# Six batches of modulation products, and half of the position bias on GpSimd

### What does this kernel compute?

```python
cond = jax.nn.silu(c)
for l in range(DEPTH):
    mod = cond @ w_ada[l] + b_ada[l]                     # (1, 6144)
    sh_a, sc_a, gt_a, sh_f, sc_f, gt_f = jnp.split(mod[:, None, :], 6, axis=-1)
    h = rms_norm(x, g_attn[l]) * (1.0 + sc_a) + sh_a
    x = x + (1.0 + gt_a) * token_mixer(h, positions, l, ...)
    h = rms_norm(x, g_ffn[l]) * (1.0 + sc_f) + sh_f
    y = swiglu(h, ...) if l == 0 else moe_ffn(h, ...)
    x = x + (1.0 + gt_f) * y
return rms_norm(x, g_final)

# in differential attention, the same bias in both layers:
dist = positions[:, q0:q1, None] - positions[:, None, :q1]
bias = jnp.transpose(rel_bias[rel_bucket(dist)], (0, 3, 1, 2))   # 32 buckets, 4 heads
logits = jnp.einsum('bqhmd,bkhmd->bhmqk', qb, kp) * scale + bias[:, :, None]
```

### What was edited?

The 24 modulation groups become six batches of 2048 columns, three in each layer. A unit now holds 128 rows of `w_ada` by 2048 columns; its four matmuls write the four column groups of the bank, and eight units accumulate one batch. ScalarE copies the bank once for a batch. One combination with 16 output columns (`"cols"`) gives the shift and scale columns of the whole batch, and each gate half of 512 columns is one more combination from the same copy (a gate belongs to batches 1 and 2). The units, copies, combinations and takes stand at new, fixed places: one batch ahead of layer 0, two in layer 0's attention, two in the dense blocks, one in layer 1's attention. The number of modulation matmuls stays 192.

The bias of heads 2 and 3 moves to GpSimd, behind its first rstd and ahead of that of the latents: for each of 31 buckets and each of the two heads one `tensor_scalar` (comparison times step) and one `tensor_tensor` addition, both 128 x 384. VectorE keeps heads 0 and 1: 16 buckets ahead of layer 0's modulation take, ten between the splits of the projections, the rest after the latents' split, none in the attention steps.

```diff
@@ -61,10 +61,10 @@
...
-BIAS_AT = (2, 3, 3, 2, 1)
+BIAS_FRONT = 16
+POOL_BIAS = {("h", 0): 31}
 BIAS_AT_UNIT = 1
 BIAS_IN_STEP = 1
-BIAS_SPLIT = 21
...
@@ -72,33 +72,56 @@
...
+ADA_UNITS = 8
+ADA_ATTENTION = {0: (2, 2, 1, 1, 1, 1, 0, 0, 0, 0, 2, 2, 1, 1, 1, 1), 1: (1,) * 8}
+ADA_DENSE = {5: 2, 6: 2, 7: 2, 8: 1, 9: 1, 13: 2, 14: 2, 15: 2, 16: 1, 17: 1}
...
-    def ada(l, g):
-        units.extend((("ada", l, g, kh), UNIT, False) for kh in range(2))
-
+    def ada(items):
+        units.extend((("ada", *item), UNIT, False) for item in items)
+
+    in_dense = ada_in_dense()
     for l in range(DEPTH):
         if l == 0:
-            for g in range(4):
-                ada(0, g)
+            ada([(0, 0, k) for k in range(ADA_UNITS)])
         for gi, (_, _, w) in enumerate(IN_GROUPS):
             units.extend((("in", l, gi, kh), 4 * w, True) for kh in range(2))
         units.extend((("uq", l, u), 3 * 384, True) for u in range(2))
         units.append((("ukv", l), UNIT, True))
-        for g in (range(4, 12) if l == 0 else range(10, 12)):
-            ada(l, g)
+        for items in ada_in_attention(l).values():
+            ada(items)
         units.extend((("wo", l, nh, kh), UNIT, True) for nh in range(2) for kh in range(2))
         if l == 0:
             for j in range(BLOCKS):
                 units.append((("A", j), UNIT, True))
+                ada(in_dense.get(2 * j, []))
                 units.append((("B", j), UNIT, True))
                 if j:
                     units.append((("C", j - 1), UNIT, True))
-                if j < 10:
-                    ada(1, j)
+                ada(in_dense.get(2 * j + 1, []))
             units.append((("C", BLOCKS - 1), UNIT, True))
     return units
...
@@ -222,6 +245,7 @@
...
+        far_pool = at_offset("far_pool", [P, 2, 384], F32, top[0] + 1024)
...
@@ -354,7 +378,11 @@
...
-        ada_groups = [(0, g) for g in range(12)] + [(1, g) for g in range(12)]
+        ada_batches = [(l, b) for l in range(DEPTH) for b in range(3)]
+        ada_gates = {0: (), 1: (0, 1), 2: (2, 3)}
+        ada_stages = [(*batch, stage) for batch in ada_batches for stage in ("cols", *ada_gates[batch[1]])]
+        ada_stage = {name: i + 1 for i, name in enumerate(ada_stages)}
+        ada_last = {batch: max(n for (l, b, _), n in ada_stage.items() if (l, b) == batch) for batch in ada_batches}
...
@@ -435,6 +463,9 @@
...
+        DENSE_STAGES = {1: (0, 2, 2), 3: (0, 2, 3), 11: (1, 0, "cols"), 19: (1, 1, "cols"), 21: (1, 1, 0)}
+        DENSE_TAKES = {1: (0, 2, 2), 2: (0, 2, 3), 6: (1, 0, "cols"), 10: (1, 1, "cols")}
...
@@ -519,6 +550,20 @@
...
                 nc.gpsimd.tensor_tensor(rstd[:, r, 0:b], ms[:, r, 0:b], neg_half[:, 0:b], ALU.pow).then_inc(rstd_ready, 1)
+                if (kind, l) == ("h", 0):
+                    pool.wait_ge(bias_started, 1)
+                for bucket in range(POOL_BIAS.get((kind, l), 0)):
+                    for i, h in enumerate((2, 3)):
+                        nc.gpsimd.tensor_scalar(far_pool[:, i, :], dist[:], float(THRESHOLDS[bucket]), rb_step[:, bucket, h:h + 1],
+                                                ALU.is_ge, ALU.mult).then_inc(pool_step, 1)
+                    for i, h in enumerate((2, 3)):
+                        pool.wait_ge(pool_step, done + 1 + i)
+                        nc.gpsimd.tensor_tensor(bias[:, h, :], bias[:, h, :], far_pool[:, i, :], ALU.add).then_inc(pool_step, 1)
+                    done += 4
+                    pool.wait_ge(pool_step, done)
+                if (kind, l) == ("h", 0):
+                    pool.wait_ge(pool_step, done)
+                    nc.gpsimd.memset(neg_half[:], -0.5).then_inc(bias_pool, 1)
...
@@ -553,11 +598,13 @@
...
-            def ada_partials(G):
-
-                act.wait_ge(unit_done, Unit(("ada", *ada_groups[G], 1)).done)
-                wait(act, ada_comb, G - 1)
-                nc.scalar.activation(ada_p[:, G % 2, :], ADA, ACT.Copy).then_inc(ada_part, 1)
+            def ada_partials(l, b):
+
+                i = ada_batches.index((l, b))
+                act.wait_ge(unit_done, Unit(("ada", l, b, ADA_UNITS - 1)).done)
+                if i >= 2:
+                    act.wait_ge(ada_comb, ada_last[ada_batches[i - 2]])
+                nc.scalar.activation(ada_p[:, i % 2, :], ADA, ACT.Copy).then_inc(ada_part, 1)
...
@@ -606,12 +653,11 @@
...
-                first = 4 if l == 0 else 22
-                n_ada = 8 if l == 0 else 2
+                copies = {6: (0, 1), 17: (0, 2)} if l == 0 else {8: (1, 2)}
                 for s in range(NS + 2):
                     S = NS * l + s
-                    if s >= 2 and s % 2 == 0 and s // 2 <= n_ada:
-                        ada_partials(first + s // 2 - 1)
+                    if s in copies:
+                        ada_partials(*copies[s])
...
@@ -703,13 +748,13 @@
             for j in range(BLOCKS):
                 if j:
                     aT_hi_part(j - 1, 2, 0)
+                if j in (5, 9):
+                    ada_partials(1, (j - 5) // 4)
                 act_hi(act, split_unit(h0 + ffn_index[("A", j)] + 3))
                 silu_part(j, 2, Unit(("B", j)), 0)
                 act_hi(act, split_unit(h0 + ffn_index[("B", j)] + 3))
                 if j:
                     act_hi(act, split_unit(h0 + ffn_index[("C", j - 1)] + 3))
-                if j < 10:
-                    ada_partials(12 + j)
...
@@ -844,8 +889,7 @@
...
-                for heads, buckets in ((range(4), range(BIAS_SPLIT)), (range(2), range(BIAS_SPLIT, BUCKETS - 1)),
-                                       (range(2, 4), range(BIAS_SPLIT, BUCKETS - 1))):
+                for heads, buckets in ((range(2), range(BUCKETS - 1)),):
...
@@ -861,25 +905,27 @@
...
-            def bias_more(n, until=2 * (BUCKETS - 1) - BIAS_SPLIT):
+            def bias_more(n, until=BUCKETS - 1):
                 for _ in range(min(n, until - bias_count[0])):
                     next(bias_work)
 
-            def ada_take(G):
-
-                l, g = ada_groups[G]
-                dve.wait_ge(ada_comb, G + 1)
-                if g in (4, 5, 10, 11):
-                    gate, row = (gate_a, gate_a_row) if g < 6 else (gate_f, gate_f_row)
+            def ada_take(l, b, stage):
+
+                n = ada_stage[(l, b, stage)]
+                dve.wait_ge(ada_comb, n)
+                if stage == "cols":
+                    nc.vector.tensor_tensor(mod[:, l, 16 * b:16 * b + 16].rearrange("p (g c) -> p c g", c=4),
+                                            ADA[:, 0:16].rearrange("p (c g) -> p c g", c=4),
+                                            b_col[:, l, 16 * b:16 * b + 16].rearrange("p (g c) -> p c g", c=4), ALU.add).then_inc(ada_used, 1)
+                else:
+                    gate, row = (gate_a, gate_a_row) if b == 1 else (gate_f, gate_f_row)
                     dve.wait_ge(row, 16 * (l + 1))
-                    half = gate[:, (g % 2) * NB:(g % 2 + 1) * NB]
+                    half = gate[:, (stage % 2) * NB:(stage % 2 + 1) * NB]
                     nc.vector.scalar_tensor_tensor(half, ADA, 1.0, half, ALU.add, ALU.add).then_inc(ada_used, 1)
-                else:
-                    nc.vector.tensor_tensor(mod[:, l, 4 * g:4 * g + 4], ADA[:, 0:4], b_col[:, l, 4 * g:4 * g + 4], ALU.add).then_inc(ada_used, 1)
-                if g in (3, 9):
-                    k = 2 * l + (g == 9)
-                    dve.wait_ge(ada_used, G + 1)
-                    base, gain = (8, g_attn) if g == 3 else (32, g_ffn)
+                if stage == "cols" and b != 1:
+                    k = 2 * l + (b == 2)
+                    dve.wait_ge(ada_used, n)
+                    base, gain = (8, g_attn) if b == 0 else (32, g_ffn)
                     nc.vector.scalar_tensor_tensor(mod_a[:, k, :], mod[:, l, base:base + 8], 1.0, gain[:, l, :], ALU.add, ALU.mult).then_inc(mod_ready, 1)
...
@@ -956,8 +1002,7 @@
...
                         if (l, kind, hp, t, m) == (0, "diff", 1, 0, 0):
 
-                            bias_more(BUCKETS)
-                            dve.wait_ge(dve_step, max(last_bias))
+                            dve.wait_ge(bias_pool, 1)
...
@@ -975,12 +1020,11 @@
...
 
                             dve.wait_ge(roped, 1)
-                        bias_more(BIAS_IN_STEP)
                     if 1 <= s <= NS:
                         dve.wait_ge(exped, 2 * S)
                         nc.vector.reciprocal(rec[:, s - 1, :], psum_p[:, s - 1, :]).then_inc(recip, 1)
-                    if s >= 2 and s % 2 == 0 and s // 2 <= n_ada:
-                        ada_take(first + s // 2 - 1)
+                    if s in takes:
+                        ada_take(*takes[s])
                     if s >= 3:
...
@@ -992,10 +1036,8 @@
...
                 if l == 0:
-                    bias_more(BIAS_AT[0])
-                    for G in range(4):
-                        ada_take(G)
-                        bias_more(BIAS_AT[1 + G])
+                    bias_more(BIAS_FRONT)
```

(111 more changed lines are left out.)

### Where does the old version spend its time?

The page is one execution under the profiler, slowest core; times in us unless marked ns, Lnnn a source line. Parts: engine busy times, 40 slices in busy tenths (PEclk is TensorE's granted clock), DMA queues, the critical chain, the costliest instruction groups (busy, mean ns, idle before and its releaser), DMA issues.

```text
span 1516.8 us, 20536 instructions
## 1 busy us (share of the span) xinstructions
PE 1378.9 (91%) x6684; PEld 1085.2 (72%) x6684; DVE 1123.9 (74%) x1570; ACT 898.5 (59%) x1373; POOL 18.3 (1%) x29
## 2 busy tenths in 40 slices
PE   3887887999999798769999999999999999999995
PEld 1766556777776776657778878878778788777884
DVE  6896655344443534667989899899898998998987
ACT  2443444343333545655777777777777777777774
POOL 0010000000000000000000000000000000000000
PEclk9998878999999899888999999999999999999998
DMA  9744633666665444035989899899888998898980
GB/s 360 296 168 144 245 139 111 250 237 248 263 238 182 143 166 181 1 111 205 355 331 349 337 354 344 340 345 359 329 345 338 356 348 337 340 362 331 349 315 28
DMA packets 57053, 401.16 MB, mean 264 GB/s; under 512 B 6448, under 2 KB 6832, under 8 KB 9776
## 3 DMA queue, kind: packets, MB, share of 16 engines
q1 hardware_dynamic: 56720, 399.52, 70.1%
q10 hardware_dynamic: 288, 1.05, 0.2%
HBM read 399.49 MB, written 1.05 MB: 264 GB/s over the span
## 4 chain that ended last, share of the span: by engine, by line
PE 73%; DVE 5%; issue 3%; ACT 2%; DVEq 0%; POOL 0%; ACTq 0%; POOLq 0%
PE bank L1239 22%; PE bank L1240 21%; PE bank L1241 21%; PE bank L1527 2%; PE bank L1449 1%; PE bank L1255 1%; DVE w_lo L423 1%; PE bank L1275 1%; ACT w_hi L417 1%; PE bank L1267 1%; PE bank L1324 1%; PE bank L1539 1%; PE bank L1540 1%; ACT ada_p L560 0%; PE bank L1353 0%
## 5 line engine op out<-in xcount | busy, mean ns | idle before, releaser
L423 DVE TENSOR_TENSOR w_lo<-raw,w_hi 128x1024 fp32r<-128x1024 f32 (+2 forms) x666 | 769.2, 1206 | 116.8 <-ACT w_hi L417 116.8
L417 ACT ACTIVATE w_hi<-raw 128x1024 fp32r<-128x1024 f32 (+2 forms) x666 | 652.8, 1041 | 78.1 <-PE bank L1241 77.1
L1239 PE MATMUL bank<-w_hi,xg_hi 128*128 128x512 f32 x704 | 287.1, 408 | 3.8 <-DVE xg_lo L1180 3.8
L1240 PE MATMUL bank<-w_lo,xg_hi 128*128 128x512 f32 x704 | 279.3, 397 | 0.0
L1241 PE MATMUL bank<-w_hi,xg_lo 128*128 128x512 f32 x704 | 279.3, 397 | 0.0
L1239 PE MATMUL bank<-w_hi,TH 128*128 128x512 f32 (+2 forms) x440 | 172.9, 393 | 6.7 <-DVE w_lo L423 4.7
L1240 PE MATMUL bank<-w_lo,TH 128*128 128x512 f32 (+2 forms) x440 | 169.2, 384 | 0.0
L1241 PE MATMUL bank<-w_hi,TL 128*128 128x512 f32 (+2 forms) x440 | 168.9, 384 | 0.0
L1241 PEld LDWEIGHTS bank<-w_hi,xg_lo 128*128 128x128 f32 x704 | 132.9, 189 | 32.0
L1239 PEld LDWEIGHTS bank<-w_hi,xg_hi 128*128 128x128 f32 x704 | 133.0, 189 | 31.8 <-issue 3.9
L1240 PEld LDWEIGHTS bank<-w_lo,xg_hi 128*128 128x128 f32 x704 | 133.3, 189 | 28.1
(11 more groups left out here) (232 smaller groups left out, 1323.2 us busy)
## 6 DMA issues: line engine op xcount, KB each, us to landing
raw<-in_w_moe SPq DMA_DIRECT2D x266, 1024.0 KB, 4.8
raw<-in_w_static SPq DMA_DIRECT2D x103, 1024.0 KB, 4.9
raw<-in_w_static SPq DMA_DIRECT2D x8, 576.0 KB, 3.9
raw<-in_w_static SPq DMA_DIRECT2D x4, 768.0 KB, 17.2
x<-in_x SPq DMA_DIRECT2D x1, 1024.0 KB, 8.3
out<-xn SPq DMA_DIRECT2D x2, 512.0 KB, 2.7
gate_a<-in_b_ada ACTq DMA_DIRECT2D x1, 512.0 KB, 8.7
gate_f<-in_b_ada ACTq DMA_DIRECT2D x1, 512.0 KB, 12.0
```

Of the source, the lines that this page charges most:

```text
L417: nc.scalar.activation(w_hi[:, u.hi_slot, hs], raw[:, u.slot, cs], ACT.Copy).then_inc(hi_ready, 1)
L423: nc.vector.tensor_tensor(w_lo[:, u.slot, cs], raw[:, u.slot, cs], w_hi[:, u.hi_slot, hs].bitcast(F32), ALU.subtract).then_inc(lo_ready, 1)
L1239: nc.tensor.matmul(dst, hi, wh, start=first, stop=False)
L1240: nc.tensor.matmul(dst, hi, wl, start=False, stop=False)
```

### How long did it take before?

| | us |
|---|---|
| median of 3 runs | 1517.13 (1516.22 to 1519.15) |
| span of the profiled execution | 1516.8 |
| PE busy | 1378.9 (91%) |
| DVE busy | 1123.9 (74%) |
| ACT busy | 898.5 (59%) |
| POOL busy | 18.3 (1%) |
| modulation products, L1255 | 60.3 in 384 records |
| GpSimd's first rstd, start and length | 18.79, 0.70 |
| GpSimd's rstd of the latents in layer 0, start and length | 79.91, 1.26 |
| first transpose of the latents in layer 0 | 104.19 |
| first scores in layer 0, first transpose of o | 138.93, 220.10 |
| first scores in layer 1, first transpose of o | 585.86, 633.73 |

### What was predicted before the run?

Outside the expert passes TensorE was taken to set the end of most stages, with GpSimd's queue against the gain. Terms -15 + 5 - 18 + 16 = -12 us, rounded to -13, gave 1504 us, range 1479 to 1526.

### Faster or slower?

New time over old: 1.046, so slower.

The changed kernel took 1587.15 us (median of 4 runs, 1586.19 to 1587.58), the kernel before 1516.85 us beside it: a ratio of 1.046, 95% interval 1.0445 to 1.0475. It is 70 us slower; a gain of 13 us was forecast. The profiled execution spans 1585.3 us.

What follows compares the result with a forecast made beforehand.

Steps and rivals of the forecast that it cites:

- the price of one GpSimd operation: GpSimd's 124 bias operations ahead of the latents' rstd: 0.75 us each, so the bias ends at 112.5 us.
- -15 + 5 - 18 + 99: Dense blocks -15 us, layer 1's attention +5, layer 0's attention -18; the last term, GpSimd's delay of the latents, was forecast +16.
- The front: Ahead of layer 0: conditions of its input come about 4.5 us earlier, a gain swallowed by the wait for GpSimd.
- Layer 0's attention: From first scores to the transposes of o: 82 us becomes 64 with VectorE's bias work gone, 18 us saved.
- Dense blocks and layer 1: Dense blocks save 15 us with copies hidden; layer 1's attention loses 5 us to four more units and a combination.
- The strongest counter-case: GpSimd's bias at 1.0 us or more an operation ends at 143 us; TensorE idles 31 us longer, about 1535 us; slower 0.21.

### Why was the prediction wrong?

**The main cause.** The changed kernel is 70 us slower since GpSimd, which was given 124 operations of 384 columns for the bias of heads 2 and 3, has the latents' rstd of layer 0 behind them in its queue. The rstd came at 201.08 us in place of 79.91; VectorE, whose next instruction needed it, waited 105.14 us, and TensorE stood idle for 99.29 us in front of weights that were not split. With GpSimd's loop cut to 10 of 31 buckets, the other 21 left out and nothing else changed, the kernel took 1487.14 us, against 1587.15: GpSimd was then done at 84.22 us, before VectorE came for the rstd. With all 124 operations kept and 21 buckets moved behind the rstd it took 1521.02 us. So, of the 100 us between the first two, the place of the work in the queue cost 66, and its lateness for the scores of heads 2 and 3, a wait of 34.4 us in that last kernel, nearly all the rest. The six batches are not the cause: with them kept and the whole bias on VectorE the kernel took 1491.0 us, 26.6 less than before the change.

**The step that failed: the price of one GpSimd operation.** The prediction saw the queue, and named the wait, but put an operation at 0.75 us, between 0.34 (the columns of a memset) and 1.0 (a tiny addition and those columns). Measured: 1.759 us for the comparison with product, 1.087 us for the addition, 1.42 in the mean, with the bias done at 200.2 us and not at 112.5. So even the upper bound was none: a memset reads nothing and compares nothing, and the tiny addition has no columns. With 1.42 us in its own sum the prediction comes near the result: the bias ends at 195.6 us (19.5 and 124 times 1.42), the latents follow 9.5 us later, that is 99 us lost in place of 16, and -15 + 5 - 18 + 99 is +71 against the measured 70. That it comes so near is in part luck. The bias ended 4.6 us later than this, for the time between the operations, and the latents followed after 11.7 us; layer 0's attention, which became 8.5 us shorter than forecast, made up for it. (The prediction's terms add up to -12; it took off 13, which decides nothing.)

Two things are in that price. When the other engines stood still the two operations took 1.56 to 1.62 and about 0.97 us. Replacing the comparison by a product, in some buckets of another run, took the first one to 0.588 us with the same input and the same per-partition factor, so about 1.0 us of it is the comparison. The rest goes with VectorE's work: up to 94 us, with VectorE busy, the means were 2.06 and 1.26 us. Over all 124 operations this makes some 15 us (an estimate: 174.9 us busy, against 124 times 1.27 to 1.30).

The Trainium skill, "GPSIMD Engine Reference", section 3.1, led to an estimate of 0.84 us for an addition of 384 columns. The trace has 0.97 to 1.02 us in the quiet stretch: the estimate is low for the addition too, though nearer than 0.75, and the measurement decides.

**The front: wrong in sign.** The conditions of layer 0's input were to come 4.5 us earlier. The first split of that input came at 53.69 us, before at 49.54: 4.2 us later. TensorE had combined the batch by 39.1 us, but VectorE took the result only at 52.23 us, behind its 16 buckets for two heads. At the pace of the kernel before (a comparison from 37.88 to 38.17 us, then four multiply-adds to 40.29) these would take 22 us, an estimate; they took 31. Each multiply-add took 828 ns between 20 and 98 us in place of 615, and the prediction had put this slowdown at nothing. With the six batches and GpSimd idle the same instruction took 613 ns, the first split came at 48.60 us, only 0.9 us earlier than before, since here too VectorE's bias work stood ahead of the take, and the latents were transposed at 103.15 us. With ten buckets on GpSimd the instruction took 853 ns and the latents came at 111.53 us; once GpSimd was done it took 615 ns again. The rows behind this, three of the changed kernel in order of time, then its group between 20 and 98 us and that of the kernel before:

```profile
37.21 1.87 PE L1309 MATMUL bank<-consts,ada_p 128*128 128x4 f32 x8 [0.71 <-ACT ada_p L607]
...
52.23 0.17 DVE L917 TENSOR_TENSOR mod<-bank,cols 128x16 f32<-128x16 f32 x1
...
53.69 1.01 DVE L945 CAST TH<-h 128x512 fp32r<-128x512 f32 x1 [1.09 <-ACT h L615]
...
L899 DVE SCALAR_TENSOR_TENSOR bias<-far,rb_step,bias 128x384 f32<-128x384 bf16 x44 | 34.7, 828 | 0.8
...
L855 DVE SCALAR_TENSOR_TENSOR bias<-far,rb_step,bias 128x384 f32<-128x384 bf16 x72 | 39.7, 615 | 0.6
```

In the trace of the changed kernel the slowdown goes with one of GpSimd's two operations (a row x2 holds two instructions):

```profile
25.51 3.39 POOL L557 TENSOR_SCALAR far_pool<-dist,rb_step 128x384 f32<-128x384 bf16 x2
...
27.50 1.35 DVE L899 SCALAR_TENSOR_TENSOR bias<-far,rb_step,bias 128x384 f32<-128x384 bf16 x2
...
28.86 2.28 POOL L561 TENSOR_TENSOR bias<-bias,far_pool 128x384 f32<-128x384 f32 x2
29.05 2.51 DVE L899 SCALAR_TENSOR_TENSOR bias<-far,rb_step,bias 128x384 f32<-128x384 bf16 x2
```

Beside GpSimd's additions VectorE's pair of multiply-adds took 2.50 to 2.60 us up to 50 us, beside its comparisons 1.26 to 1.46; with GpSimd idle a pair takes 1.15. The Trainium skill, "GPSIMD Engine Reference", section 1, says that GpSimd shares its SBUF interfaces with VectorE and that they contend where a VectorE instruction runs in a 2-port mode or has two SBUF inputs. The multiply-add has two; beside the additions the trace agrees, beside the comparisons it shows little of it.

**Layer 0's attention: right in kind, too small.** 18 us were to go; 26.5 went (81.2 us to 54.7). The six batches with the whole bias on VectorE took it to 65.3 us, so 15.9 us are theirs; they have half the combinations, and no group waits for the one before, but what each of the two is worth was not measured. The other 10.6 us went where VectorE's bias steps left the attention. But of these 10.6 us the kernel with ten buckets on GpSimd gave 8.4 back ahead of the latents, so that it beats the batches alone by only 3.9 us, with 21 buckets of two heads not computed at all.

**Dense blocks and layer 1: right in sum.** -15 and +5 us were forecast for the dense blocks and for layer 1's attention. The stretch up to layer 1's latents shrank by 19.0 us, the one behind them grew by 9.0: -10 in both sums, each part 4 us larger than forecast, so that the sum is right by two errors that cancel. In the dense blocks the chain of waits has no copy between products and combination any more. Its products come to 15.1 us, as forecast, and its combinations to 2.6 (one of 1.05 and two of 0.79), where the prediction had counted five of 1.05; that is most of the 4 us there. The 4 us behind layer 1's latents stay open.

**The strongest counter-case** was this very one, with 1.0 us or more an operation and about 1535 us; slower was given a chance of 0.21, on a price that no row of the kernel before could carry. The rows bounded it from one side only, and the range should have followed the unknown, not the middle of two bounds.

### What carries over to other kernels?

Before a loop is put on an idle engine, ask what that engine still has to deliver behind it: two small operations of an in-order queue held up everything here, and moving them between the buckets was worth 66 us with the same work. Look also at what the busy neighbour pays: with ten of 31 buckets on GpSimd VectorE's multiply-adds beside them went from 613 to 853 ns, and the kernel, with the other 21 left out, gained only 3.9 us over the one with the whole bias on VectorE. Price an operation by a row with the same operator and number of inputs, or let the range span what is not known. And split a change that mixes two ideas: the six batches without GpSimd's share gave 26.6 us, which the other half hid.

### What did the runs show of the hardware?

- On GpSimd a `tensor_scalar` of 128 x 384 with a comparison takes 1.56 to 1.62 us undisturbed, with two products 0.588 us, with a product and a sum of numbers 0.515 us; an addition of two tiles takes 0.97 to 1.02 us.
- GpSimd and VectorE slow each other: GpSimd's two operations went to 2.06 and 1.26 us, VectorE's multiply-add of 384 columns from 613 to 853 ns, its split of 1024 columns from 1221 to 1633 ns between 20 and 98 us. VectorE's comparison of 384 bf16 columns, with one tile read, hardly changed (253 and 275 ns).
- The multiply-add slows beside GpSimd's additions (a pair 2.50 to 2.60 us, 1.15 undisturbed), much less beside its comparisons (1.26 to 1.46 us).
- After the stall TensorE's products of 512 columns were 0.42 to 0.43 us apart (205.21, 205.63, 206.06), and 0.23 us before it (91.79, 92.02, 92.24). The granted clock was 1.00 (2.4 GHz) from 90 to 104 us, 0.53 in the mean from 104 to 204, 0.50 (1.2 GHz) from 204 to 208, when the products had resumed, and 0.96 from 208 to 212.
